# Storing bf16 weights in later passes, and moving an attention tile's units within a feed-forward pass

### Which function is being tuned?

```python
def _conv_ffn(h, w_up, conv_w, conv_b, w_down):
    up = h @ w_up
    ...
    up = lax.conv_general_dilated(up, rhs, ...) + conv_b      # width 3, causal, depthwise
    gate, val = up[..., :D_FF], up[..., D_FF:]                # D_FF = 2816
    return (jax.nn.silu(gate) * val) @ w_down

def reference(x, mem, norm_mix_g, w_in, pool_w, ...):
    h = _rms_norm(x, norm_mix_g[l])
    proj = h @ w_in[l]                                        # u (512), q, k, v (8 heads of 64)
    ...
    q = _rope(_rms_norm(q, q_norm_g[l]), pos)
    k = _rope(_rms_norm(k, k_norm_g[l]), pos)
    attn = _moba_attention(q, k, v)...                        # own block of 256 and the best 3 before it
    pool = _pool_mixer(u, pool_w[l], pool_scale[l])
    x = x + jnp.concatenate([pool, attn], axis=-1) @ w_out[l]
    h = _rms_norm(x, norm_xattn_g[l])
    m = _rms_norm(mem, norm_mem_g[l])
    x = x + _cross_attention(h, m, w_xq[l], w_xkv[l], ...)    # 4 heads of 256
    h = _rms_norm(x, norm_ffn_g[l])
    x = x + _conv_ffn(h, w_up[l], conv_w[l], conv_b[l], w_down[l])
```

### Which lines change?

The store of each `up` and `down` piece moves to pass 1, 2 or 3 by the piece's number modulo 3. Those of `w_qk`, `w_v`, `w_u` move to tile 2, and those of the odd pieces of `w_xq` and `w_xo` to pass 2. Until its store a piece is loaded from f32 with a cast. The attention units of tile 1 are laid out to be done when the first down projection begins (tile 2's: the third; tile 3's: the fifth; the others', as before, the sixth), and the normalization steps `ht1` are spaced out over more pieces.

```diff
@@ -26,6 +26,7 @@
 SLACK = (0.0,) * 8
+ALL_UNITS_BY = (5, 0, 2, 4, 5, 5, 5, 5)
 HELD = 0.0
@@ -92,7 +93,7 @@
-    last = next((n for n, p in enumerate(pieces) if p[0] == ("down", 5)), len(pieces))
+    last = next((n for n, p in enumerate(pieces) if p[0] == ("down", ALL_UNITS_BY[a])), len(pieces)) if a < NT else len(pieces)
@@ -178,7 +179,7 @@
             if kind == "sqs" and i >= 0:
-                norms = [1, 2, 3, 0, 0, 0, 0, 4, 5, 6, 7]
+                norms = [1, 2, 3] + [0] * 12 + [4, 0, 0, 5, 0, 0, 6, 0, 0, 7]
@@ -381,6 +382,14 @@
+    def store_pass(kind, n):
+
+        if kind in ("up", "down"):
+            return 1 + n % 3
+        if kind in ("qk", "v", "u"):
+            return 2
+        return 2 if kind in ("xq", "xo") and n % 2 else 0
+
     def weight(key, src, done, count):
@@ -394,7 +403,7 @@
-        later = key[0] in ("up", "down") and key[1] == 0 and key[2] % 2 == 1
+        later = bool(what) and key[1] < store_pass(*what)
         if what and not again and not later:
             place = kept[what] = len(kept)
             stores[s] += 1
```

### What does the profiler show before the change?

The page is one execution under the profiler, slowest core; times in us unless marked ns, Lnnn a source line. Parts: engine busy times, 40 slices in busy tenths (PEclk is TensorE's granted clock), DMA queues, the critical chain, the costliest instruction groups (busy, mean ns, idle before and its releaser), DMA issues.

```text
span 2333.8 us, 45382 instructions; the slowest of 8 cores (2319.6 to 2333.8 us)
## 1 busy us (share of the span) xinstructions
PE 2119.6 (91%) x14006; PEld 1045.8 (45%) x14006; DVE 1429.8 (61%) x2586; ACT 1409.1 (60%) x2314; POOL 487.3 (21%) x479
## 2 busy tenths in 40 slices
PE   5879878998899989999999999999999999998899
PEld 1534334443444445444454544545445454553333
DVE  5656983769637783568726687265762656712494
ACT  4455543655546666467766687566786568883451
POOL 1300660017200360005500054000540002400031
PEclk9889999999999999999999999999999999999999
DMA  9878989467773544645355343553434623334244
GB/s 214 155 210 186 209 158 221 142 169 192 171 210 98 163 116 147 183 130 143 108 170 180 109 145 115 172 162 113 134 116 145 190 93 110 104 105 146 81 136 136
DMA packets 133718, 349.29 MB, mean 150 GB/s; under 512 B 15472, under 2 KB 22384, under 8 KB 133104
## 3 DMA queue, kind: packets, MB, share of 16 engines
q1 hardware_dynamic: 120032, 305.07, 42.9%
q0 software_dynamic: 13456, 41.33, 11.3%
HBM read 337.20 MB, written 48.76 MB: 165 GB/s over the span
## 4 chain that ended last, share of the span: by engine, by line
PE 61%; DVE 13%; issue 12%; ACT 6%; POOL 5%; DMA 2%; DVEq 0%; ACTq 0%; SPq 0%; POOLq 0%
PE dd L753 21%; PE dd L1143 11%; PE dd L1066 7%; PE dd L892 5%; POOL SCR L733 4%; DVE SCR L1658 4%; PE dd L1087 3%; PE dd L944 3%; PE dd L844 2%; ACT PT L1377 2%; DVE HT L1469 1%; DVE SCR L1661 1%; DVE SCR L1702 1%; PE dd L911 1%; PE dd L806 1%
## 5 line engine op out<-in xcount | busy, mean ns | idle before, releaser
L753 PE MATMUL dd<-HT,WR 128*128 128x512 bf16 x3160 | 748.4, 384 | 59.2 <-DVE SCR L1661 44.9
L733 POOL TENSOR_TENSOR SCR<-SCR 128x512 f32<-128x512 f32 x176 | 228.2, 1297 | 1406.6 <-DVE SCR L1664 1406.6
L753 PEld LDWEIGHTS dd<-HT,WR 128*128 128x128 bf16 x3160 | 295.0, 98 | 425.3 <-issue 119.5
L1377 ACT ACTIVATE PT<-dd 128x1024 bf16<-128x1024 f32 (+2 forms) x387 | 366.4, 961 | 133.7 <-PE dd L1066 88.1
L1143 PE MATMUL dd<-SCR,WR 128*128 128x512 bf16 x1320 | 317.6, 379 | 4.3 <-DVE SCR L1661 2.9
L1391 ACT ACTIVATE SCR<-dd,VEC 128x512 f32<-128x512 f32 x352 | 273.5, 777 | 77.8 <-PE dd L753 54.7
L1658 DVE SCALAR_TENSOR_TENSOR SCR<-dd,VEC,SCR 128x511 f32<-128x511 f32 x352 | 262.0, 744 | 81.2 <-ACT ZZ L1392 80.2
L1661 DVE SCALAR_TENSOR_TENSOR SCR<-dd,VEC,SCR 128x510 f32<-128x510 f32 x352 | 263.6, 749 | 38.2 <-DVE SCR L1658 1.8
L1066 PE MATMUL dd<-QTA,KR 80*128 80x512 bf16 x896 | 269.2, 382 | 13.0 <-ACT SCR L1377 5.2
L1212 ACT ACTIVATE SCR<-XT 128x512 bf16<-128x512 f32 x128 | 80.8, 631 | 285.7 <-DVE XT L1476 275.4
L1377 ACT ACTIVATE SCR<-dd 128x1024 bf16<-128x1024 f32 (+2 forms) x189 | 176.5, 934 | 47.9 <-PE dd L1066 34.0
(11 more groups left out here) (164 smaller groups left out, 2652.1 us busy)
## 6 DMA issues: line engine op xcount, KB each, us to landing
WR<-kept_d SPq DMA_DIRECT2D x223, 512.0 KB, 4.3
WR<-kept_d SPq DMA_DIRECT2D x102, 352.0 KB, 3.4
XS<-xT SPq DMA_DIRECT2D x112, 256.0 KB, 4.5
WR<-kept_d SPq DMA_DIRECT2D x73, 256.0 KB, 3.1
XT<-xT SPq DMA_DIRECT2D x64, 256.0 KB, 5.3
yT<-OST SPq DMA_DIRECT2D x64, 256.0 KB, 5.1
kept_d<-WR SPq DMA_DIRECT2D x26, 512.0 KB, 7.7
WR<-w_up POOLq DMA_DIRECT2D x23, 512.0 KB, 9.8
```

The source lines that it names most:

```text
L733: pool.tensor_tensor(VL[m % 3], GA[m % 3], VL[m % 3], op=ALU.mult).then_inc(g_mul, 1)
L753: mm = pe.matmul(PSB[bank][:, 0:cols], wt[:, k, cc * 128:(cc + 1) * 128], src[:, k, 0:cols], start=(k == 0), stop=(k == KC - 1))
L1377: act.activation(PT3[m % 3][:, 0:end], DD[m % 2][:, 0:end], AF.Exp, scale=0.125).then_inc(a_pt, 1)
```

### How fast was the old version?

| | before |
|---|---|
| three timed runs | 2337.99, 2586.1, 2603.8 us |
| the profiled execution's own time | 2334.89 us |
| its span, slowest core | 2333.8 us |
| the other cores' spans | 2319.6 to 2333.6 us |
| granted TensorE clock, mean by core | 0.979 to 0.982 |
| read from and written to HBM by the profiled core | 337.20 MB, 48.76 MB |

### What did the forecast say?

TensorE was taken to bound most of the kernel (91% busy), less so its first third, with DMA saturated to 68 us. Terms -5, -5, -2, 0 and +2 sum to -10 us, from 2338 to 2328 us, range 2304 to 2346 us.

### Did it help?

Change in run time: +0.46%.

The kernel became slower, by about half a per cent: 2349.35 us, median of 9 runs, against 2339.37 us, and the ratio of the undisturbed runs is 1.0046 with a 95% interval of 1.0031 to 1.0061.

What follows compares the result with a forecast made beforehand.

Steps and rivals of the forecast that it cites:

- Taking 14 us of stores out of the saturated start: Start: 4.2 MB of w_qk, w_v, w_u stores leave the DMA-saturated stretch; a third to half reaches the end, -5 us.
- About a quarter of tile 1's 32 attention units: Pass 0: about 6 us of TensorE work moves from down projections into the groups' 22.8 us of idle time, -5 us.
- The smaller move of tile 2's units: Tile 2's attention units, moved less far than tile 1's: -2 us.
- The later normalization steps: Normalization steps placed later: 0 us.
- 38 MB more of casting loads: Passes 1 to 3: 117 us more DMA engine time, mostly under TensorE's work; loads wait for GpSimd, +2 us.
- The other side that I named: Passes 1 and 2: late casting loads cost half of 44 groups about 1 us each, start unchanged; 2355 us, no own chance.

### Why was the prediction wrong?

The measured outcome, +0.46%, comes mainly from the weights that are stored later and therefore cast again, and not from the moved attention units. With all the later stores and the old order of work the kernel took 1.0046 (1.0027 to 1.0065) times the time of before, as with the whole change (1.0031 to 1.0061); with every store where it was and the new order alone it took 1.0015 (1.0003 to 1.0027). Which of the later stores carry the loss depends on the order. Under the new order it is the small weights (w_qk, w_v, w_u, odd w_xq and w_xo): with these alone stored at their first load, and all else of the change in place, the ratio was 1.0010 (0.9999 to 1.0021). Under the old order storing `up` and `down` by thirds in passes 1 to 3 alone cost 0.41%, and deferring the small weights too brought it to 0.46%.

The thirds cost under the new order as well, but there they also give back. Against the new order alone they took 3.6 us more in the groups and down projections of pass 1 and 1.9 us more right behind them, and 6.0 us less between pass 0's down projections and pass 1's cross-attention (31.0 to 25.0 us), presumably because pass 0's `down` stores are gone from its crowded down projections; that was not tried alone. A kernel with the new order and the small weights alone deferred was not run, so what they cost without the thirds is open.

- **Taking 14 us of stores out of the saturated start was to give 5 us. This failed in sign.** The DMA share to 68 us fell from 1.00 to 0.88, and TensorE was busy 36.1 us there against 36.0 us before. Then three casting loads of w_qk ran beside the input tiles of tile 1; TensorE's idle time for these tiles' squares rose from 5.6 to 8.7 us, and the start took 1.6 us more (154.8 to 156.4 us, mean of the cores), 1.1 us of which went again with the small weights put back. Relieving a saturated DMA that TensorE is not waiting for gave nothing here; I took the share for the wait.
- **About a quarter of tile 1's 32 attention units was to move from the down projections into the groups and gain 5 us. The move was mis-sized and the gain did not come.** By the order that the kernel lays out, 4 of the 32 units came before the first down projection before the change and all 32 after it. TensorE's idle time in the groups fell from 23.0 to 19.2 us (11.1 us of it for VectorE's convolution, which had been 22.8, and 7.6 us for the attention's own product), so the units did fill gaps. But groups and down projections together took 179.6 and 179.5 us: in the bare down projections TensorE idled 6.6 us for VectorE, which waited for results to leave for HBM, and TensorE was at 1.2 GHz for 20.9 us of the two stretches instead of 5.5 us. I had looked at where the units went and not at what they had covered.
- **The smaller move of tile 2's units was to gain 2 us. With the whole change it gained nothing.** Groups and down of pass 1 took 179.3 and 179.5 us. The new order alone gained 5.5 us there, and lost 3.9 us right behind, in the output projections of pass 2.
- **The later normalization steps were put at 0.** Nothing contradicts it: with all the later stores, the attention units where they were and the steps spaced the ratio was 1.0037 (1.0025 to 1.0050), against 1.0046 (1.0027 to 1.0065) with the steps unspaced.
- **38 MB more of casting loads were to stay mostly under TensorE's work and cost 2 us. This is the term that carried the error.** Together with the 5 us at the start the later stores were to gain 3 us; alone, under the old order, they cost 0.46%, about 11 us. The amount was right (37.7 MB) and the free DMA share was there, but the loads cost in three ways that a share does not show. They landed beside data with a deadline: in pass 1's cross-attention the DMA share went from 0.37 to 0.78 on one core, the last store of the new keys took 15 us to land instead of 4, and VectorE and then TensorE waited for it (TensorE 2.5 us in the mean, against 0.5). They came together with their stores in the same stretch; with the small weights' stores one tile earlier that wait was 10.2 us in pass 0. And GpSimd's issue of a casting load lengthened a VectorE operation in the groups, from 1.44 to 2.07 us where it fell together with a GpSimd tensor operation: with the thirds alone the longer operation comes to 4.6 us in the groups of pass 1, which lost 5.9 us.
- **The other side that I named** (2355 us, casting loads late behind GpSimd, groups waiting for them) had the right direction and source and the wrong step. The groups did not wait for weights. In the groups of pass 1 with the thirds alone, TensorE's idle time rose from 16.7 to 21.4 us, all of it on VectorE: 15.0 to 17.7 us for the convolution to free a bank, 1.1 to 3.3 us for the attention's product.

A part of all this is TensorE's clock, which the prediction left out. From the start to pass 3's cross-attention it had 49 us at 1.2 GHz before and 78 us after (mean of the cores), and 65 us with the small weights put back. At that level matmuls of 512 columns started every 0.43 us instead of every 0.22 us, so where TensorE is the limit half of such time is lost: by this estimate at most 14 of the 14 us between the traced executions before and after, and at most 6 of the 9 us that putting the small weights back gained. It is not the whole cause: with the later stores and the units where they were it had 55 us, 6 more than before, and the kernel took 1.0037 times as long. How much is the clock's and how much the waits' was not separated, and what made the clock fall is open.

On the shared port, the Trainium skill, "GPSIMD Engine Reference", section Key points, says that GpSimd shares its SBUF interfaces with VectorE and contends with VectorE instructions that have two SBUF inputs. The operation here has two, and the trace agrees: 0.69 us alone, 1.44 us over a GpSimd tensor operation. "DMA: Bandwidth & Descriptors" of the Trainium skill, section SWDGE vs HWDGE vs iDMA, adds that the descriptors of a DMA issued from GpSimd are computed in software on one of its cores. That an issue with a tensor operation behind it makes the VectorE operation 2.07 us is this case's measurement, and why it does so was not isolated.

### What carries over to other kernels?

When a store of a cast weight is put off, count the extra casting load against what else moves in the stretch where it lands: tiles with a deadline, stores that another engine waits for, and any VectorE operation with two SBUF inputs that runs beside the engine that issues it. Before work is moved out of a phase to fill gaps elsewhere, ask what that phase is bound by without it: here the down projections, laid bare, ended on their own transfers. Judge parts of a change in company as well as alone: storing `up` and `down` by thirds cost 0.41% with the old order, and with the new order the ratio was 1.0010 with the thirds and 1.0015 without. And before a step's time is averaged over the cores, look at each core's granted clock: with the small weights stored a tile earlier, two cores at 0.81 hid that pass 1's cross-attention had shortened as forecast.

### What did the runs show of the hardware?

A VectorE product of two SBUF operands (128x512, f32 in, bf16 out) took 0.69 us alone or over a GpSimd DMA issue (0.59 us), 1.44 us over GpSimd tensor operations, and 2.07 us over an issue followed by a tensor operation.

The granted clock of TensorE fell more often after the change, though it was busier. In the groups of pass 0 on core 4, before (first) and after:

```profile
218.00:331.40 113.40, 89.76 (x411) 37.59 (x416) 102.27 (x143) 53.33 (x116) 70.14 (x75) 1.00 0.95 191
```

```profile
220.50:351.50 131.00, 110.98 (x698) 53.56 (x708) 109.85 (x173) 77.63 (x146) 72.56 (x76) 0.96 0.69 119
```

TensorE was busy 79% of the first stretch at a granted clock of 1.00, and 85% of the second at 0.96. In the mean of the cores it had none of pass 0's groups at 1.2 GHz before, 10.7 us after the change and 7.7 us with the new order alone. Just before one such fall, of 6.8 us (core 0 after the change, at 314.5 us), its longest idle gap was 0.5 us.

From the start to pass 3's cross-attention it had 49 us at 1.2 GHz before (mean of the cores), 78 us after, 65 us with the small weights back, 67 us with the order alone, 59 us with the thirds alone and 77 us with the small weights stored a tile earlier, where two cores had 157 us at a granted clock of 0.81 besides. What makes the clock fall was not isolated.
